# Loading the next tile's x between the output blocks of this one, and handing staging buffers out from a free list

## The chip, the cores and the metric

The kernel runs on all 8 cores of one Trainium2 chip. Each core computes one of the 8 batch elements with the same program and its own input; the cores exchange nothing. The metric is the time of the slowest core in device microseconds (us).

## The reference

Two layers of a conditioned trunk over x of 4096 rows and 1024 columns in f32 for each batch element. `ada_mod` turns the conditioning vector c into shift, scale and gate of each of six sub-layers, with a 1024 x 3072 matrix each.

```python
for l in range(DEPTH):                      # 2 layers
    shift, scale, gate = ada_mod(c, w_ada[l, 0], b_ada[l, 0])
    h = rmsnorm(x, norm_g[l, 0]) * (1.0 + scale) + shift
    x = x + 0.5 * gate * swiglu(h, w_ff1[l, 0], w_ff3[l, 0], w_ff2[l, 0])   # D_FF = 2816
    ...  # shift, scale, gate and h of sub-layer 1
    z = h @ w_in[l]                         # 1024 x 4104
    # columns of z: retention q, k, v, gate (4 heads of 128), with rotary on q and k;
    # mLSTM q and k (causal conv of width 4, silu), v, output gate, input and forget gates
    y_ret = silu(r_g) * head_norm(retention_chunkwise(rq, rk, rv))
    y_ml = head_norm(sigmoid(m_o) * mlstm_chunkwise(mq, mk, mv, i_pre, f_pre))
    x = x + gate * (concat([y_ret, y_ml]) @ w_out[l])
    ...  # sub-layer 2: a second SwiGLU as above
return rmsnorm(x, g_final)
```

## The kernel before

A core goes through its 4096 rows in four tiles of T = 1024 rows (`ti` 0 to 3). The tile lies in SBUF with features on the partitions as `xT` (128 x 8 x 1024, f32). Dependencies of `xT` are kept for each feature group `kc` and each half of 512 columns, `XB[kc][s]`, not for each block of 128 rows. For a tile the order of the program is: `load_x`, `rotary_tables`, and for each of two layers `ffn(l, 0)`, `mixer(l)`, `ffn(l, 1)`; then `store_out`. A helper (`Prog`) records the instructions of each engine in program order and puts a semaphore wait in front of an instruction that reads or overwrites what another engine or a DMA has to finish first. Each engine then works through its own list in order. All DMAs are issued by SP (SyncE), in order: a DMA whose buffer isn't free yet holds up those behind it in the list.

Staging. Weights, x and output all pass through three buffers `stg0` to `stg2` of 128 x 2048 f32, handed out in rotation (`_w["st"]`). `wload` issues a DMA into the next of them, and `wcast` turns the weights to bf16 in one of six `wbf` buffers, on ACT two times in three and on POOL the third. A staging buffer can be overwritten when its last reader is done.

Tile boundary. `store_out` normalises `xT` (`rms_stats` on ACT and PE, then 16 multiplications on DVE), and for each block of 128 rows does two groups of four 128 x 128 f32 transposes on PE (L240) into a PSUM bank each, copies one bank with DVE (L266) and one with ACT (L264) into a staging buffer, and issues a DMA of 0.5 MB to `out`. `load_x` of the next tile is the reverse: a DMA of 0.5 MB of x into a staging buffer, two groups of four transposes, two copies into `xT`. Both use three PSUM banks in rotation (`nbank4`). `rotary_tables` follows, with a DMA of the positions into `cosT`, a chain of instructions on DVE and two on ACT, and then the first norm of the tile.

Conditioning. `mods_piece(idx, pi)` loads 1 MB of `w_ada` into a staging buffer, and multiplies straight from there on PE (f32, 128 x 256, tile names `ps<-stg,small`), so here the reader that frees the buffer is PE. 24 such pieces (`mods_gen([0, 1])`) run ahead of tile 0. The other 48 run in tile 0 alone, in the background: 36 in the mixer of layer 0 and 12 in that of layer 1. `run_chunks`, which steps the generators of the chunkwise recurrences of two heads, advances the generator `BGR` by one piece every sixth step:

```python
            _bgc[0] += 1
            if BGR[0] is not None and _bgc[0] % 6 == 0:
                next(BGR[0], None)
```

A mixer has four such stretches of `run_chunks`: retention pairs 0 and 1, then mLSTM pairs 0 and 1. Between them weights are loaded and projected: q and k of retention pair 1 (2 loads); v, output gate, gates, q and k ahead of mLSTM pair 0 (7 loads); q and k of mLSTM pair 1 (2 loads).

Of the kernel before, what the change touches and what calls it, by code (L numbers as in the profile page):

```python
# [13 lines left out]
D = 1024  # L14
# [4 lines left out]
T = 1024  # L19
NS = T // 512  # L20
NCH = T // 128
KC = 8
# [185 lines left out]
def build(nt_run=SEQ // T, stage=7):  # L208
# [3 lines left out]
    x_d = dram("x", [SEQ, D], F32)  # L212
# [15 lines left out]
    def mark(name):  # L228
        PH.append((name, P.cnt["dve"]))
    P.phases = PH  # L230

    def sb(shape, dt, name=None):
        _n[0] += 1
        return nc.alloc_sbuf_tensor(name or f"t{_n[0]}", list(shape), dt).ap()

    def mm(out, lhsT, rhs, start, stop, r, w):
        P.op("pe", lambda e: e.matmul(out, lhsT, rhs, start=start, stop=stop), r, w)  # L237

    def tr(out, in_, ident, r, w):
        P.op("pe", lambda e: e.transpose(out, in_, ident), r, w)  # L240
# [9 lines left out]
    def tt(eng, out, a, b, op, r, w):  # L250
        P.op(eng, lambda e: e.tensor_tensor(out, a, b, op), r, w)  # L251

    def ts(eng, out, a, s1, s2, op0, op1, r, w):
        if s2 is None:
            P.op(eng, lambda e: e.tensor_scalar(out, a, s1, None, op0), r, w)  # L255
        else:
            P.op(eng, lambda e: e.tensor_scalar(out, a, s1, s2, op0, op1), r, w)  # L257

    def stt(out, a, scalar, b, op0, op1, r, w):
        P.op("dve", lambda e: e.scalar_tensor_tensor(out, a, scalar, b, op0, op1), r, w)  # L260

    def cp(eng, out, in_, r, w):
        if eng == "act":
            P.op("act", lambda e: e.activation(out, in_, AF.Copy), r, w)  # L264
        else:
            P.op(eng, lambda e: e.tensor_copy(out, in_), r, w)  # L266
# [4 lines left out]
    def dma(key, out, in_, r, w):  # L271
        P.dma(key, lambda e: e.dma_start(out=out, in_=in_), r, w)
# [5 lines left out]
    identf = CON[:, 0:128]; maskT = CON[:, 128:256]; onesf = CON[:, 256:384]  # L278
# [34 lines left out]
        b = (4, 5, 6, 0)[_ro[0]]  # L313
        return PSB[b], PB[b]

    from collections import deque
    _pfree = deque(range(8))

    def pget():
        b = _pfree.popleft()  # L320
        return PSB[b], PB[b], b

    def pput(b):
        _pfree.append(b)
# [3 lines left out]
    def nbank4():  # L328
        _pi[0] = (_pi[0] + 1) % 3
        return PSB[_pi[0]], PB[_pi[0]]  # L330

    xT = sb([128, KC, T], F32, "xT")
    XB = [[P.buf(f"x{k}_{s}") for s in range(NS)] for k in range(KC)]
# [17 lines left out]
    NST, NBF = 3, 6  # L351
    STG = [sb([128, 2048], F32, f"stg{i}") for i in range(NST)]; BSTG = [P.buf(f"stg{i}") for i in range(NST)]
    WBF = [sb([128, 2048], BF16, f"wbf{i}") for i in range(NBF)]; BWBF = [P.buf(f"wbf{i}") for i in range(NBF)]
    _w = {"st": 0, "bf": 0, "ce": 0}

    def wload(src, a, b):
        i = _w["st"]; _w["st"] = (i + 1) % NST
        v = STG[i][:, 0:a * b].rearrange("p (a b) -> p a b", a=a)
        dma(f"stg{i}", v, src, [], [BSTG[i]])
        return v, BSTG[i]  # L360

    def wbf(a, b):
        i = _w["bf"]; _w["bf"] = (i + 1) % NBF
        return WBF[i][:, 0:a * b].rearrange("p (a b) -> p a b", a=a), BWBF[i]
# [10 lines left out]
    def wpiece(src, a, b):  # L375
        sv, sbuf_ = wload(src, a, b)
        bv, bbuf = wbf(a, b)
        wcast(bv, sv, [sbuf_], [bbuf])
        return bv, bbuf
# [3 lines left out]
    act(scT, cT, AF.Silu, [Bvec], [Bsm])  # L383
    ROWS = [sb([1, 256], F32, f"rows{i}") for i in range(1)]; BROWS = [P.buf(f"rows{i}") for i in range(1)]

    def mods_piece(idx, pi):
        l, s_ = divmod(idx, 3)
        wsrc = wada_d[l, s_].rearrange("(kc p) f -> p kc f", p=128)
        sv, sbf = wload(wsrc[:, :, pi * 256:(pi + 1) * 256], KC, 256)
        ps, pb, ib = pget()  # L390
        for kc in range(KC):
            mm(ps[0:1, 0:256], scT[:, kc:kc + 1], sv[:, kc, :], kc == 0, kc == KC - 1, [sbf, Bsm], [pb])
        rw_, brw_ = ROWS[0], BROWS[0]
        cp("dve", rw_, ps[0:1, 0:256], [pb], [brw_])
        for jj in range(2):
            mm(ps[:, 256 + jj:257 + jj], rw_[0:1, jj * 128:(jj + 1) * 128], onesf[0:1, 0:1], True, True,
               [brw_, Bcon], [pb])
        cp("dve", MODS[:, idx, pi * 2:pi * 2 + 2], ps[:, 256:258], [pb], [BMOD[idx]])
        pput(ib)

    def mods_gen(idxs):
        for idx in idxs:
            for pi in range(12):
                mods_piece(idx, pi)
                yield
            mods_finish(idx)

    def mods_finish(idx):
        s_ = idx % 3
        tt("dve", MODS[:, idx, 0:24], MODS[:, idx, 0:24], bada[:, idx * 24:(idx + 1) * 24], ALU.add,  # L410
           [BMOD[idx], Bvec], [BMOD[idx]])
        stt(MODS[:, idx, 24:32], MODS[:, idx, 8:16], 1.0, normg[:, idx * 8:(idx + 1) * 8], ALU.add, ALU.mult,
            [BMOD[idx], Bvec], [BMOD[idx]])
        ts("dve", MODS[:, idx, 32:40], MODS[:, idx, 16:24], 0.5 if s_ != 1 else 1.0, None, ALU.mult, None,
           [BMOD[idx]], [BMOD[idx]])

    for _ in mods_gen([0, 1]):
        pass
# [40 lines left out]
    WCB = sb([128, 32], F32, "wcb"); BWCB = P.buf("wcb")  # L459
    WCS = sb([32, 128], F32, "wcs"); BWCS = P.buf("wcs")  # L460

    def stg_slot():
        i = _w["st"]; _w["st"] = (i + 1) % NST
        return i, STG[i][:, 0:D], BSTG[i]

    def load_x(ti):
        for blk in range(NCH):
            si, xin, bxin = stg_slot()
            dma(f"stg{si}", xin, x_d[ti * T + blk * 128: ti * T + (blk + 1) * 128, :], [], [bxin])
            for k4 in range(2):  # L470
                ps, pb = nbank4()
                for q in range(4):
                    kc = k4 * 4 + q
                    tr(ps[:, q * 128:(q + 1) * 128], xin[:, kc * 128:(kc + 1) * 128], identf,
                       [bxin, Bcon], [pb])
                dst = xT[:, k4 * 4:(k4 + 1) * 4, blk * 128:(blk + 1) * 128]
                wb = [XB[k4 * 4 + q][blk // 4] for q in range(4)]
                cp("act" if (blk + k4) % 2 else "dve", dst, ps.rearrange("p (a b) -> p a b", a=4), [pb], wb)

    def rotary_tables(ti):  # L480
        A, BA = BIG[0][:, 0:T], BBIG[0]
# [17 lines left out]
    def rms_stats(s):  # L499
        for kc in range(KC):  # L500
            sq, bsq = nsc()
            act(sq, xT[:, kc, s * 512:(s + 1) * 512], AF.Square, [XB[kc][s]], [bsq])
            mm(PSB[7], onesf, sq, kc == 0, kc == KC - 1, [Bcon, bsq], [PB[7]])
        ln, bln = nsc()
        act(ln, PSB[7], AF.Ln, [PB[7]], [bln], bias=EPS, scale=1.0 / D)
        act(RSTD[s % 2], ln, AF.Exp, [bln], [BRSTD[s % 2]], scale=-0.5)
        return RSTD[s % 2], BRSTD[s % 2]
# [381 lines left out]
    def mixer(l, ti):  # L889
# [4 lines left out]
        if ti == 0:  # L894
            BGR[0] = mods_gen([2, 3, 4] if l == 0 else [5])
# [29 lines left out]
    def store_out(ti, final):  # L925
        rsl = []
        for s in range(NS):
            if final:
                rs, brs = rms_stats(s)
            for kc in range(KC):  # L930
                xs = xT[:, kc, s * 512:(s + 1) * 512]
                if final:
                    stt(xs, xs, gfin[:, kc:kc + 1], rs, ALU.mult, ALU.mult, [XB[kc][s], Bvec, brs], [XB[kc][s]])
        for blk in range(NCH):
            s = blk // 4
            si, xo, bxo = stg_slot()
            for k4 in range(2):
                ps, pb = nbank4()
                for q in range(4):
                    kc = k4 * 4 + q  # L940
                    tr(ps[:, q * 128:(q + 1) * 128], xT[:, kc, blk * 128:(blk + 1) * 128], identf,
                       [XB[kc][s], Bcon], [pb])
                cp("act" if k4 else "dve", xo[:, k4 * 512:(k4 + 1) * 512], ps, [pb], [bxo])
            dma(f"stg{si}", out_d[ti * T + blk * 128: ti * T + (blk + 1) * 128, :], xo, [bxo], [])

    for ti in range(nt_run):
        mark(f"t{ti}.load")
        load_x(ti)
        rotary_tables(ti)
        st = 0  # L950
        for l in range(2):
            for sub in range(3):
                st += 1
                if st > stage:
                    break
                if sub == 0:
                    ffn(l, 0, ti)
                elif sub == 1:
                    mixer(l, ti)
                else:  # L960
                    ffn(l, 1, ti)
        mark(f"t{ti}.store")
        store_out(ti, final=(stage >= 7))
# [26 lines left out]
```

How the kernel before makes its waits and increments, by code:

```python
        def do_wait(engobj, k, v):  # L111
            if k.startswith("D:"):
                engobj.wait_ge(dsem[k[2:]], v)
            else:
                engobj.wait_ge(sems[k][(v - 1) // EPOCH], (v - 1) % EPOCH + 1)
# [1 line left out]
        def run(engname, engobj):  # L117
            i = 0
            for fn, waits, dkey in self.ops[engname]:
                for k, v in waits:
                    do_wait(engobj, k, v)
                ins = fn(engobj)
                if dkey is not None:
                    ins.then_inc(dsem[dkey], 16)
                else:
                    i += 1
                    ins.then_inc(sems[engname][(i - 1) // EPOCH], 1)
            if engname == "sp":
                for k, v in self.dcnt.items():
                    engobj.wait_ge(dsem[k], v)
                for e in CENG:
                    v = self.cnt[e]
                    if v:
                        engobj.wait_ge(sems[e][(v - 1) // EPOCH], (v - 1) % EPOCH + 1)
```

## Time and profile before

| what | value |
|---|---|
| profiled execution, time | 8692.07 us |
| its span on the slowest core (core 4) | 8690.5 us |
| spans of the eight cores | 8652.0 to 8690.5 us |
| runs shown | 8695.29, 8698.3, 9459.11, 9478.67 us, median 9078.7 us |
| PE, DVE, ACT, POOL busy | 77%, 49%, 35%, 12% of the span |
| DMA | 840.88 MB, mean 97 GB/s |
| mean granted TensorE clock | 0.875 of full speed |

The profiled execution is described by its slowest core. Its time is 1.6 us over its span. The median stands between two clusters of runs and is the time of none; the profile is of an execution like the two near 8697 us. The time of an execution like that one is what is compared here.

### The profile page before, as it was taken

To read this page: it belongs to the slowest core of one execution; us is meant where nothing else is said; L and a number is where in the kernel's file an instruction comes from. 1 tells how busy PE (TensorE), PEld (TensorE's weight loads), DVE (VectorE), ACT (ScalarE), POOL (GpSimd) and SP (SyncE) were. 2 spreads that over 40 slices of the span, in tenths; PEclk is the share of its full clock that TensorE was granted. 3 is DMA by queue.
4 is the path that set the end of the run, shared out by engine and by line. 5 is a ranking of instruction groups with operands and counts; after the bars stand their busy time and mean duration, and the time that the engine had idled before them with its cause. 6 is when DMAs were issued, how large, how long until landed. Compare 5 with 4: busy or idle time off the path is not lost.

```text
span 8690.5 us, 111034 instructions; the slowest of 8 cores (8652.0 to 8690.5 us)
## 1 busy us (share of the span) xinstructions
PE 6672.5 (77%) x31700; PEld 3163.8 (36%) x32152; DVE 4284.6 (49%) x9420; ACT 3012.2 (35%) x5669; POOL 1060.9 (12%) x853
## 2 busy tenths in 40 slices
PE   6977688875978759876788757897587875988568
PEld 2333233442333423343333433334233342334333
DVE  2533455435545355544555445553554535554455
ACT  1232333334233342334323344324433244233442
POOL 1011011110101200111101211102010020111110
PEclk8988799986989769997899878998698986999689
DMA  5444333441433314333233322342133431433223
GB/s 173 139 86 99 103 125 122 92 93 49 140 105 112 59 44 146 117 73 49 97 127 123 67 45 101 123 126 45 59 127 104 126 49 54 136 117 83 49 79 106
DMA packets 649643, 840.88 MB, mean 97 GB/s; under 512 B 21600, under 2 KB 586976, under 8 KB 649056
## 3 DMA queue, kind: packets, MB, share of 16 engines
q1 hardware_dynamic: 649056, 833.76, 34.3%
q8 instruction: 282, 4.62, 0.2%
q14 instruction: 305, 2.50, 0.1%
HBM read 816.93 MB, written 16.78 MB: 96 GB/s over the span
## 4 chain that ended last, share of the span: by engine, by line
PE 60%; DVE 18%; issue 10%; ACT 6%; DMA 3%; POOL 1%; DVEq 1%; ACTq 0%; SPq 0%; POOLq 0%
PE ps L237 59%; DVE xT L260 6%; DVE sc L260 3%; ACT wbf L264 1%; DVE gT L251 1%; DVE sc L251 1%; POOL hT L257 1%; ACT st L248 1%; DMA stg<-w_in 1%; DVE f L260 1%; PE ps L240 1%; ACT big L264 1%; DVE sc L255 1%; DVEq L115 1%; ACT sc L248 1%
## 5 line engine op out<-in xcount | busy, mean ns | idle before, releaser
L237 PE MATMUL ps<-hT,wbf 128*128 128x512 bf16 x14032 | 3291.1, 387 | 237.4 <-ACT big L264 95.4
L237 PEld LDWEIGHTS ps<-hT,wbf 128*128 128x128 bf16 x14336 | 1419.8, 99 | 2001.2 <-issue 396.2
L260 DVE SCALAR_TENSOR_TENSOR xT<-ps,mods,xT 128x512 f32<-128x512 f32 x2944 | 2008.9, 743 | 227.4 <-PE ps L237 227.0
L237 PE MATMUL ps<-gT,wbf 128*128 128x512 bf16 x5508 | 1437.7, 378 | 271.4 <-DVE xT L260 256.0
L248 ACT ACTIVATE sc<-ps 128x512 f32<-128x512 f32 x760 | 452.4, 597 | 2696.7 <-PE ps L237 2684.8
L251 DVE TENSOR_TENSOR gT<-sc,ps 128x512 bf16<-128x512 f32 x704 | 484.6, 688 | 1670.9 <-PE ps L237 1582.8
L264 ACT ACTIVATE wbf<-stg 128x2048 bf16<-128x2048 f32 (+2 forms) x571 | 904.3, 1604 | 366.6 <-PE ps L237 295.5
L266 POOL CAST wbf<-stg 128x2048 bf16<-128x2048 f32 (+1 forms) x221 | 413.7, 1872 | 4237.4 <-PE ps L237 4049.0
L237 PEld LDWEIGHTS ps<-gT,wbf 128*128 128x128 bf16 x5632 | 496.8, 97 | 1105.7 <-issue 630.0
L237 PE MATMUL ps<-sc,con 128*128 128x512 f32 x896 | 466.1, 680 | 317.9 <-ACT sc L248 317.9
L237 PE MATMUL ps<-wbf,hT 128*128 128x256 bf16 (+1 forms) x5120 | 529.7, 264 | 99.1 <-ACT wbf L264 62.5
L251 DVE TENSOR_TENSOR sc<-xT,rstd 128x512 f32<-128x512 f32 x384 | 259.3, 736 | 556.3 <-PE ps L237 275.9
L237 PEld LDWEIGHTS ps<-wbf,hT 128*128 128x128 bf16 x5120 | 448.1, 102 | 184.5 <-issue 116.1
L257 POOL TENSOR_SCALAR hT<-sc,mods 128x512 bf16<-128x512 f32 x192 | 277.2, 1456 | 1534.0 <-DVE sc L251 1314.2
L237 PEld LDWEIGHTS ps<-sc,con 128*128 128x128 f32 x896 | 193.7, 221 | 577.2 <-issue 574.7
L237 PE MATMUL ps<-vtm,sct 128*128 128x129 bf16 (+1 forms) x512 | 128.6, 258 | 320.8 <-DVE sct L251 210.9
L248 ACT ACTIVATE sc<-xT 128x512 f32<-128x512 f32 x448 | 263.9, 622 | 259.3 <-PE ps L237 221.9
L260 DVE SCALAR_TENSOR_TENSOR sc<-big,vec,sc 128x512 f32<-128x512 f32 x384 | 296.3, 772 | 40.8 <-DVE sc L260 0.9
L237 PE MATMUL ps<-stg,small 128*1 128x256 f32 x1152 | 296.0, 416 | 12.7 <-DMA stg<-w_ada 12.3
L251 DVE TENSOR_TENSOR sc<-ps,cosT 128x512 f32<-128x512 f32 x128 | 88.5, 691 | 436.2 <-PE ps L237 337.8
L237 PE MATMUL ps<-yT,wbf 128*128 128x512 bf16 x1000 | 250.6, 410 | 62.4 <-ACT wbf L248 61.5
L240 PE MATMUL ps<-identb,ytm 128*128 128x128 bf16 x512 | 117.2, 274 | 175.1 <-DVE ytm L257 138.8
(129 smaller groups left out, 4488.8 us busy)
## 6 DMA issues: line engine op xcount, KB each, us to landing
stg<-w_ff SPq DMA_DIRECT2D x528, 1024.0 KB, 6.4
stg<-w_in SPq DMA_DIRECT2D x128, 1024.0 KB, 13.2
stg<-w_ada SPq DMA_DIRECT2D x72, 1024.0 KB, 6.0
stg<-w_out SPq DMA_DIRECT2D x32, 1024.0 KB, 5.0
stg<-x SPq DMA_DIRECT2D x32, 512.0 KB, 4.7
out<-stg SPq DMA_DIRECT2D x32, 512.0 KB, 2.9
cosT<-pos SPq DMA_DIRECT2D x4, 512.0 KB, 6.1
con<-consts SPq DMA_DIRECT2D x1, 705.0 KB, 6.1
```

Source lines behind the costliest of these rows:

```text
L115: engobj.wait_ge(sems[k][(v - 1) // EPOCH], (v - 1) % EPOCH + 1)
L237: P.op("pe", lambda e: e.matmul(out, lhsT, rhs, start=start, stop=stop), r, w)
L240: P.op("pe", lambda e: e.transpose(out, in_, ident), r, w)
L248: P.op("act", lambda e: e.activation(out, in_, func, **kw), r, w)
L251: P.op(eng, lambda e: e.tensor_tensor(out, a, b, op), r, w)
L255: P.op(eng, lambda e: e.tensor_scalar(out, a, s1, None, op0), r, w)
L257: P.op(eng, lambda e: e.tensor_scalar(out, a, s1, s2, op0, op1), r, w)
L260: P.op("dve", lambda e: e.scalar_tensor_tensor(out, a, scalar, b, op0, op1), r, w)
L264: P.op("act", lambda e: e.activation(out, in_, AF.Copy), r, w)
L266: P.op(eng, lambda e: e.tensor_copy(out, in_), r, w)
```

## The change

The rotation over the staging buffers becomes a free list, `_sfree`. An ordinary weight load takes a buffer from its head and puts it back at its end at once, which is the same rotation. Conditioning pieces and x blocks are split into a load and a use; the load of piece or block n + 1 is put in the program ahead of the use of n, and the buffer goes back to the list only after its use. For tiles 1 to 3 `load_x` is gone: `store_out` alternates, for each block, output transposes and DMA with the load's transposes of the same block of the next tile.

```diff
+    _sfree = deque(range(NST))
-    def wload(src, a, b):
-        i = _w["st"]; _w["st"] = (i + 1) % NST
+    def wload(src, a, b, hold=False):
+        i = _sfree.popleft()
         v = STG[i][:, 0:a * b].rearrange("p (a b) -> p a b", a=a)
         dma(f"stg{i}", v, src, [], [BSTG[i]])
+        if hold:
+            return v, BSTG[i], i
+        _sfree.append(i)
         return v, BSTG[i]
+    def stg_put(i):
+        _sfree.append(i)
...
-    def mods_piece(idx, pi):
+    def mods_load(idx, pi):
...
+        return wload(wsrc[:, :, pi * 256:(pi + 1) * 256], KC, 256, hold=True)
+    def mods_piece(idx, pi, ld):
+        sv, sbf, si = ld
         ps, pb, ib = pget()
         for kc in range(KC):
             mm(ps[0:1, 0:256], scT[:, kc:kc + 1], sv[:, kc, :], kc == 0, kc == KC - 1, [sbf, Bsm], [pb])
+        stg_put(si)
...
     def mods_gen(idxs):
-        for idx in idxs:
-            for pi in range(12):
-                mods_piece(idx, pi)
-                yield
-            mods_finish(idx)
+        todo = [(idx, pi) for idx in idxs for pi in range(12)]
+        ld = mods_load(*todo[0])
+        for n, (idx, pi) in enumerate(todo):
+            nld = mods_load(*todo[n + 1]) if n + 1 < len(todo) else None
+            mods_piece(idx, pi, ld)
+            ld = nld
+            if pi == 11:
+                mods_finish(idx)
+            yield
...
+    def load_dma(ti, blk):
+        i = _sfree.popleft()
+        xin = STG[i][:, 0:D]
+        dma(f"stg{i}", xin, x_d[ti * T + blk * 128: ti * T + (blk + 1) * 128, :], [], [BSTG[i]])
+        return xin, BSTG[i], i
+    def load_blk(blk, ld):
+        xin, bxin, si = ld
...
+        stg_put(si)
     def load_x(ti):
+        ld = load_dma(ti, 0)
         for blk in range(NCH):
+            nld = load_dma(ti, blk + 1) if blk + 1 < NCH else None
+            load_blk(blk, ld)
+            ld = nld
... (in store_out, after the final norm)
+        nxt_t = ti + 1 if (ti + 1 < nt_run) else None
+        ld = load_dma(nxt_t, 0) if nxt_t is not None else None
         for blk in range(NCH):
             s = blk // 4
-            si, xo, bxo = stg_slot()
+            nld = load_dma(nxt_t, blk + 1) if (nxt_t is not None and blk + 1 < NCH) else None
+            si = _sfree.popleft()
+            xo, bxo = STG[si][:, 0:D], BSTG[si]
...
             dma(f"stg{si}", out_d[ti * T + blk * 128: ti * T + (blk + 1) * 128, :], xo, [bxo], [])
+            stg_put(si)
+            if nxt_t is not None:
+                load_blk(blk, ld)
+                ld = nld
     for ti in range(nt_run):
-        load_x(ti)
+        if ti == 0:
+            load_x(ti)
```

## Rows read from the trace of the kernel before

**Rows 1.** The page: busy time of each engine; shares of the chain that ended last.

```profile
PE 6672.5 (77%) x31700; PEld 3163.8 (36%) x32152; DVE 4284.6 (49%) x9420; ACT 3012.2 (35%) x5669; POOL 1060.9 (12%) x853
...
PE 60%; DVE 18%; issue 10%; ACT 6%; DMA 3%; POOL 1%; DVEq 1%; ACTq 0%; SPq 0%; POOLq 0%
```

**Rows 2.** Windows, three tile boundaries: us, busy (count) by engine, clock, DMA share, GB/s.

```profile
2449.50:2486.60 37.10, 21.15 (x116) 19.04 (x116) 10.70 (x17) 9.56 (x16) 0.00 (x0) 0.69 0.76 247
4526.20:4561.90 35.70, 19.80 (x116) 17.19 (x116) 10.78 (x18) 9.54 (x16) 0.00 (x0) 0.79 0.78 264
6597.60:6635.90 38.30, 20.41 (x116) 17.32 (x116) 10.95 (x18) 9.56 (x16) 0.00 (x0) 0.72 0.73 251
```

**Rows 3.** Windows inside the first boundary: while blocks are stored; then to the first load's transposes.

```profile
2449.50:2462.20 12.70, 9.11 (x52) 8.05 (x52) 5.40 (x9) 4.78 (x8) 0.00 (x0) 0.77 0.74 288
2462.20:2469.50 7.30, 0.04 (x1) 0.07 (x2) 0.00 (x0) 0.00 (x0) 0.00 (x0) 0.50 0.93 239
```

**Rows 4.** Timeline of the first boundary: start, us, engine, line, count, idle before it.

```profile
2449.47 1.28 DVE L266 COPY stg<-ps 128x512 f32<-128x512 f32 x2
...
2450.30 6.26 PE L240 MATMUL ps<-con,xT 128*128 128x128 f32 x32 [6.40 <-DVE stg L266]
2450.93 11.16 SPq L272 DMA_DIRECT2D out<-stg  x8
2451.54 0.60 ACT L264 ACTIVATE stg<-ps 128x512 f32<-128x512 f32 x1 [0.69 <-PE ps L240]
...
2462.18 18.93 SPq L272 DMA_DIRECT2D stg<-x  x8
...
2481.22 0.38 SPq L272 DMA_DIRECT2D cosT<-pos  x1
...
2486.61 0.68 DVE L266 CAST big<-cosT 128x1024 f32<-128x1024 int32 x1
```

**Rows 5.** The page's DMA issues: count, KB of one, median us from issue to landing.

```profile
stg<-w_in SPq DMA_DIRECT2D x128, 1024.0 KB, 13.2
stg<-w_ada SPq DMA_DIRECT2D x72, 1024.0 KB, 6.0
...
stg<-x SPq DMA_DIRECT2D x32, 512.0 KB, 4.7
out<-stg SPq DMA_DIRECT2D x32, 512.0 KB, 2.9
cosT<-pos SPq DMA_DIRECT2D x4, 512.0 KB, 6.1
```

**Rows 6.** Waits of SP: waiting and releasing instruction, us, times, longest.

```profile
SPq L115 <- PE ps L237: 585.8, 72, 38.6
```

**Rows 7.** Timeline of tile 0, layer 0, from retention pair 0 to pair 1.

```profile
624.28 10.09 SPq L272 DMA_DIRECT2D stg<-w_in  x2
...
638.79 0.37 SPq L272 DMA_DIRECT2D stg<-w_ada  x1
...
642.80 10.48 PE L237 MATMUL ps<-hT,wbf 128*128 128x512 bf16 x39 [2.64 <-ACT wbf L264]
```

**Rows 8.** The same from retention pair 1 to the mLSTM projections.

```profile
736.48 39.91 SPq L272 DMA_DIRECT2D stg<-w_in  x7
...
742.36 0.37 SPq L272 DMA_DIRECT2D stg<-w_in  x1
...
756.91 15.92 PE L237 MATMUL ps<-wbf,hT 128*128 128x256 bf16 x120 [5.06 <-ACT wbf L264]
```

**Rows 9.** The same from mLSTM pair 0 to pair 1.

```profile
938.27 6.44 SPq L272 DMA_DIRECT2D stg<-w_in  x2
...
952.48 6.89 SPq L272 DMA_DIRECT2D stg<-w_ada  x2
...
959.44 5.55 PE L237 MATMUL ps<-hT,wbf 128*128 128x512 bf16 x15 [5.82 <-ACT wbf L264]
```

**Rows 10.** Tile 0, layer 1, from retention pair 0 to pair 1.

```profile
1802.57 6.39 SPq L272 DMA_DIRECT2D stg<-w_in  x2
```

More of the change, by code:

```diff
@@ L1 @@
 import math
+from collections import deque
 import numpy as np
@@ L314, in nro @@
         return PSB[b], PB[b]
-    from collections import deque
     _pfree = deque(range(8))
@@ L384, in build @@
     ROWS = [sb([1, 256], F32, f"rows{i}") for i in range(1)]; BROWS = [P.buf(f"rows{i}") for i in range(1)]
-    def mods_piece(idx, pi):
+    def mods_load(idx, pi):
         l, s_ = divmod(idx, 3)
         wsrc = wada_d[l, s_].rearrange("(kc p) f -> p kc f", p=128)
-        sv, sbf = wload(wsrc[:, :, pi * 256:(pi + 1) * 256], KC, 256)
+        return wload(wsrc[:, :, pi * 256:(pi + 1) * 256], KC, 256, hold=True)
+    def mods_piece(idx, pi, ld):
+        sv, sbf, si = ld
         ps, pb, ib = pget()
@@ L460, in build @@
     WCS = sb([32, 128], F32, "wcs"); BWCS = P.buf("wcs")
-    def stg_slot():
-        i = _w["st"]; _w["st"] = (i + 1) % NST
-        return i, STG[i][:, 0:D], BSTG[i]
+    def load_dma(ti, blk):
[5 more added lines that the diff above has]
+        xin, bxin, si = ld
+        for k4 in range(2):
+            ps, pb = nbank4()
+            for q in range(4):
+                kc = k4 * 4 + q
+                tr(ps[:, q * 128:(q + 1) * 128], xin[:, kc * 128:(kc + 1) * 128], identf, [bxin, Bcon], [pb])
+            dst = xT[:, k4 * 4:(k4 + 1) * 4, blk * 128:(blk + 1) * 128]
+            wb = [XB[k4 * 4 + q][blk // 4] for q in range(4)]
+            cp("act" if (blk + k4) % 2 else "dve", dst, ps.rearrange("p (a b) -> p a b", a=4), [pb], wb)
+        stg_put(si)
     def load_x(ti):
+        ld = load_dma(ti, 0)
         for blk in range(NCH):
[L468 to L478, printed above, removed]
+            nld = load_dma(ti, blk + 1) if blk + 1 < NCH else None
+            load_blk(blk, ld)
+            ld = nld
     def rotary_tables(ti):
```

## The prediction

> **What bounds the kernel now.** I read the page first. PE is busy for 77% of the span and carries 60% of the chain that ended last; DMA carries 3% of that chain [rows 1]. The reader should see that a change that only moves transfers can work on a few per cent at most. Then I asked for the stretches that the change touches. The first is the tile boundary: from the first copy of an output block to the start of the rotary tables it takes 37.1, 35.7 and 38.3 us, 111.1 us together, of which PE works 61.4 [rows 2]. That is 1.3% of the span: even a boundary that cost nothing beyond PE's busy time would bring 50 us, 0.6%. The second is tile 0's mixers, where conditioning pieces share the three staging buffers with the projections' weights. There PE waits for a cast of just-landed weights at each change of stage: 2.64, 5.06 and 5.82 us in the rows shown [rows 7 to 9].
>
> **Part 1, conditioning pieces ahead of tile 0 (24) and within a stretch of chunks: nothing.** SP isn't tied to the place where PE uses the data. It waits only until a buffer is free: 72 times it waited for PE's f32 multiplications, once for each of the 72 pieces [rows 6]. With three buffers in rotation the load of piece n + 3 goes out when piece n is done. I followed the free list by hand: with loads 0 and 1 out, use 0 gives its buffer to the end, load 2 takes the third, load 3 takes the one of use 0. That is the same rotation and the same order in SP's list, so 0 us. The Trainium skill (Trainium Kernel Development and Optimization, Best Practices) says to double-buffer so that DMA overlaps compute. By it this part should gain; the row shows a rotation that is already three deep, so I give it no gain.
>
> **Part 2, conditioning pieces at a change of stage: a loss.** Here the order in SP's list does change. The generator stops with piece n + 1 already asked for and its buffer held, where before it stopped with nothing asked for. So that w_ada load stands ahead of the weights of the next stage, and each weight load takes the buffer, and so the issue time, of one place later. In tile 0 there are four such changes of stage with the generator alive (three in layer 0, one in layer 1).
> - Retention pair 0 to 1, layer 0: the q load goes from 624.28 to the second place, 624.28 + 10.09 - 0.37 = 634.00, and k from there to 638.79 [rows 7]. q is 9.7 us later and k 4.8; q was the one waited for, and lands behind less. I take 8 us.
> - To the mLSTM projections: 736.48 to 742.36, 5.9 us [rows 8]. I take 6. Behind it, five more loads go through two free buffers where they had three; the cover is the projection of 15.9 us and the gates' stage, against a landing of 13.2 us [rows 5, 8]. If that cover fails, 2 us more.
> - mLSTM pair 0 to 1: q from 938.27 to 938.27 + 6.44 - 0.37 = 944.34, 6.1 us, k from there to 952.48, 8.1 us [rows 9]. I take 7.
> - Layer 1, retention pair 0 to 1: 1802.57 to 1808.59, 6.0 us [rows 10]. I take 6.
>
> Sum 8 + 6 + 7 + 6 = 27 us. All of it lies on the path, as PE already waits for these casts. The low end: if not the issue but the transfers in flight set the landing, each place costs about what the extra piece takes, less one queue's overlap, some 4 us against 6.0 for a lone piece [rows 5], 16 us together. The high end: 10 us each, the largest shift of an issue, 40 us. At the end of each mixer the held buffer costs nothing: the output weights are cast tens of us later.
>
> **Part 3, the boundary: a small gain, three times.** Before, eight output blocks go out in 12.7 us [rows 3], nothing runs on PE for 7.3 us until the first x lands (DMA share 0.93 at 239 GB/s, three loads in flight) [rows 3], and the load takes the rest. Removed: those 7.3 us, as x blocks 0 and 1 are now asked for before the final norm, with free buffers. Added: two chains that tie blocks together.
>
> First, PE and copies. `XB` is kept for halves, so the output transposes of block b + 1 wait until the x copies of block b are in `xT`. A group of four transposes starts at 2450.30 and its copy at 2451.54, 1.24 us later, and takes 0.60 on ACT, 0.64 on DVE (1.28 for two) [rows 4]. Two groups overlap: the order is output a, output b, load a, load b. Load b starts some 0.75 us after load a (a group of four at 6.26/32 us each is 0.78) [rows 4]; its copy is done 0.75 + 1.24 + 0.6 = 2.6 us after load a started; output b of the next block then starts, and load a of the next block 0.75 us later. Period: 3.3 us a block.
>
> Second, the buffers. With two held for x, only one is left for output. The list gives: x load b + 1 takes the buffer of output b - 1, so SP waits until that output has landed (2.9 us), then the load lands (4.7 us) [rows 5], then load b + 1's groups run and output b + 2's copies end 4.3 us after load a started (2.55 + 1.24 + 0.6). Three blocks take 0.1 + 2.9 + 0.1 + 4.7 + 0.3 + 4.3 = 12.4 us, 4.1 us a block. The Trainium skill (DMA: Bandwidth & Descriptors, Anatomy of one DMA) says that DMA engines do not wait on semaphores: the wait stands on the issuing sequencer before dispatch. So the waiting x load also holds back the output behind it in SP's list; rows of SP in order show the same.
>
> Starting from output 0's last copy (call it zero; 1.4 us after the first copy, as before) the two chains together give output 3 at 12.2, output 4 at 15.6, output 5 at 19.0, output 6 at 24.4 and output 7 at 27.7 us. The last x copies are in at 29.3. Then what is late next: the positions' DMA stands behind output 7 in SP's list. Before, it was issued at 2481.22, 5.4 us before the tables start [rows 4], and its landing was covered. Now it goes out at 27.7 + 0.5 and lands 5.5 us on (at most 5.4 in this place before, 6.1 in the median [rows 5]), at 33.7, and the tables start there: 1.4 + 33.7 = 35.1 us after the first copy, against (37.1 + 35.7 + 38.3)/3 = 37.0 before [rows 2]. Gain 1.9 us a boundary, 6 us for three. A check by bytes: eight outputs and six x blocks of 0.52 MB are 7.3 MB, at 264 GB/s [rows 2] 28 us.
>
> Bounds. If the DMA chain never bites, output 7 is out after 7 x 3.3 = 23.1, the tables start 1.4 + 23.1 + 5 = 29.5 us after the first copy, gain 7.5 each, 22 us. If an x block takes 6.1 us, as the positions' transfer of the same size does [rows 5], two turns of the chain cost 2.8 us more, and the tables wait 0.5 + 6.1: 1.4 + 30.5 + 6.6 = 38.5, a loss of 1.5 each, 5 us. I stay at 6 us, as SP's outputs went out 1.5 us apart before (11.16 us for eight [rows 4]) and landed in 2.9.
>
> **Part 4, the rest: nothing.** `load_x` of tile 0 keeps its order. The last tile stores as before. The instructions are as many. The next feed-forward's first weights are cast before the boundary; its second set, issued after the positions, has a whole group of matmuls to land.
>
> **Sum.** 8692.07 + 27 - 6 = 8713 us, against the profiled execution's 8692.07 (span 8690.5). The median of the runs shown, 9078.7, lies between two clusters; my number is for an execution like the profiled one, whose like are the runs at 8695.29 and 8698.3. Two per cent, about what a measurement of this kernel can tell from no change, is 174 us.
>
> **The rivals.**
> - *The loss is there and outweighs the gain* (forecast): 8713, between 8692 + 16 - 22 = 8686 and 8692 + 40 + 5 = 8737. For it: PE waits at exactly the casts that are moved back. Chance 0.55.
> - *The boundary gives its full gain, and the pieces cost little*: 8692 - 22 + 16 = 8686, and with part 2 at nothing 8670. For it: DMA is busy only 0.73 to 0.78 of the boundary [rows 2]. Against: only one buffer is left for output. Chance 0.25.
> - *The change doesn't do what it says*: SP was ahead already, the held buffer's place is made up by shorter queues, and the boundary only trades its 7.3 us for the late positions: 8692, give or take 10. Chance 0.12.
> - *Slower, by one mechanism at the boundary*: the dependence through `XB` makes the groups strictly serial. A group, its copy and the way back take 1.24 + 0.64 + 0.13 (a DVE copy ends at 2450.16 by half of the 1.28, PE starts at 2450.30) = 2.0 us; 32 groups take 64 us instead of 37, plus 5 for the positions, 3 x 32 = 96 us, with part 2 8692 + 96 + 27 = 8815. It decides against the change from a period of 4.2 us a block on ((37.0 - 1.4 - 6.0)/7). Against: two independent groups follow each other on PE. Chance 0.08.
>
> **How the numbers follow.** The predicted time is the forecast's, 8713. The range takes in its bounds, the second rival's end with part 2 at nothing (8670), and some 0.2% by which executions differ (8695.29 and 8698.3 stand 3 and 6 us above the profiled one; the cores of one execution spread over 38): 8660 to 8765. All cases but the last, which is at 1.4%, lie within 1%, so faster by over 2% 0.02, within 2% 0.95, slower by over 2% 0.03, the latter for serial groups together with slower landings.
>
> **What the changed profile would show.** Part 1: the 24 pieces ahead of tile 0 as before. Part 2: at the four changes of stage a w_ada load where the first w_in load stood, and longer waits of PE for casts, about 8 instead of 2.6 and 12 instead of 5.8. Part 3: x loads and outputs alternate on SP some 4 us a block apart from block 2 on, SP waits for landed outputs, DVE waits for the positions ahead of the tables, and the stretch of [rows 2] is 35 us. The prediction would be wrong if the weights landed sooner after their later issue, if the stretch grew beyond 40 us, or if the granted clock moved: PE's 6672.5 busy us turn 1% of clock into some 50 us.

## The result, and the profile after

The changed kernel stands at 1.0067 of the kernel before, 95% interval 1.0038 to 1.0096: slower by about 58 us (0.0067 x 8697), between 33 and 83, and within the 2% that count as the same. The forecast was 21 us slower (1.0024). The medians of all runs, 9042.49 (9 runs) against 8980.1 us (12 runs), mix in executions in which one die or both ran at a lower granted clock, so below I compare cores at 0.868 of full speed or more; where an *end* of a kernel is given, it is the slowest core of a die whose four cores all did. The changed kernel's ends lie at 8734 to 8783 us, median 8758 (10 dies).

The spans of the changed kernel's profiled execution; I read core 4:

```profile
core 4: 8731.3 us, clock 0.871
core 5: 8736.1 us, clock 0.871
core 6: 8736.7 us, clock 0.871
core 7: 8750.1 us, clock 0.871
```

The first step was a table by stage. SP's list runs through the whole program in order, so the first issue of each group of loads marks a stage. Each entry is the time between two such marks, in us, as the median over 8 cores of the kernel before and 4 of the changed one:

| stage | before | changed | difference |
|---|---|---|---|
| mixer layer 0, tile 0 | 622.0 | 638.7 | +16.7 |
| mixer layer 1, tile 0 | 509.2 | 515.7 | +6.5 |
| boundary 1 (first output to first weights behind the positions) | 29.5 | 41.4 | +11.9 |
| boundary 2 | 28.5 | 40.4 | +11.9 |
| boundary 3 | 29.5 | 40.4 | +10.9 |
| both mixers of tiles 1 to 3, sum | 2659.4 | 2659.3 | -0.1 |

So 23 us come from the conditioning pieces and 35 us from the boundaries, together the 58. No other stage differs by more than 4 us.

Windows over the three boundaries of the changed kernel, core 4, from the first output copy to the start of the rotary tables, as in [rows 2]:

```profile
2458.70:2506.80 48.10, 24.88 (x116) 19.52 (x116) 10.80 (x18) 9.44 (x16) 0.00 (x0) 0.61 0.56 168
4540.80:4588.20 47.40, 24.92 (x116) 19.75 (x116) 10.94 (x18) 9.45 (x16) 0.00 (x0) 0.61 0.58 173
6629.40:6676.10 46.70, 24.88 (x116) 20.02 (x116) 10.93 (x17) 9.45 (x16) 0.00 (x0) 0.61 0.56 174
```

The forecast was 35.1 us. The same 116 matmuls run in each; the DMA engines are busy 0.56 of the time at 168 to 174 GB/s, where they were busy 0.73 to 0.78 at 247 to 264 [rows 2]. A stage that moves the same bytes in more time with idler DMA engines has transfers that wait for something.

The timeline of SP in the first boundary says for what (core 4; to be read against the two blocks of eight in [rows 4]):

```profile
2460.15 0.34 SPq L273 DMA_DIRECT2D out<-stg  x1
2462.84 0.33 SPq L273 DMA_DIRECT2D stg<-x  x1
2463.35 0.34 SPq L273 DMA_DIRECT2D out<-stg  x1
2468.46 0.33 SPq L273 DMA_DIRECT2D stg<-x  x1
2468.88 0.39 SPq L273 DMA_DIRECT2D out<-stg  x1
2474.44 0.33 SPq L273 DMA_DIRECT2D stg<-x  x1
...
2491.60 0.33 SPq L273 DMA_DIRECT2D stg<-x  x1
2492.02 8.92 SPq L273 DMA_DIRECT2D out<-stg  x2
2501.03 0.38 SPq L273 DMA_DIRECT2D cosT<-pos  x1
```

Each x load is followed by an output 0.42 to 0.51 us later, and then nothing is issued for 5.1 us or more. The first output has no x load ahead of it, and the next issue stands only 2.7 us behind it. SP's own waits in this window (waiting, releasing, us, times, longest), and the page's landings of the changed kernel, core 4, against [rows 5]:

```profile
SPq L114 <- DMA out<-stg: 28.5, 7, 5.1
```

```profile
stg<-x SPq DMA_DIRECT2D x32, 512.0 KB, 4.3
out<-stg SPq DMA_DIRECT2D x32, 512.0 KB, 5.1
cosT<-pos SPq DMA_DIRECT2D x4, 512.0 KB, 5.7
```

SP spends 28.5 us waiting for landed outputs, and the median output lands in 5.1 us where it took 2.9. The end of the boundary, in DVE's timeline of core 4 (start, us, what, idle before it and what ended it):

```profile
2499.15 0.69 DVE L267 COPY stg<-ps 128x512 f32<-128x512 f32 x1 [7.22 <-DMA out<-stg]
2501.25 0.69 DVE L267 COPY xT<-ps 128x512 f32<-128x512 f32 x1 [1.41 <-PE ps L241]
2506.80 0.69 DVE L267 CAST big<-cosT 128x1024 f32<-128x1024 int32 x1 [4.86 <-DMA cosT<-pos]
```

The copy for the last output waits 7.2 us for the output before it, as it was given that one's buffer, and then the tables wait 4.9 us for the positions, which stand behind the last output.

At a change of stage in tile 0, retention pair 0 to 1, the timeline of core 4 against [rows 7]:

```profile
608.80 0.37 SPq L273 DMA_DIRECT2D stg<-w_ada  x1
...
616.67 5.15 SPq L273 DMA_DIRECT2D stg<-w_in  x2
617.76 3.61 PE L238 MATMUL ps<-stg,small 128*1 128x256 f32 x16
...
632.57 30.34 PE L238 MATMUL ps<-hT,wbf 128*128 128x512 bf16 x125 [9.74 <-ACT wbf L265]
```

PE is through with its last piece's long multiplications at 621.4 (617.76 + 3.61). It then waits 9.74 us for the cast of q, where it waited 2.64 before. From mLSTM pair 0 to 1, against [rows 9], the larger wait is on the second of the two weights:

```profile
939.65 8.46 SPq L273 DMA_DIRECT2D stg<-w_in  x2
...
951.22 5.08 PE L238 MATMUL ps<-hT,wbf 128*128 128x512 bf16 x15 [2.33 <-ACT wbf L265]
964.41 7.71 PE L238 MATMUL ps<-hT,wbf 128*128 128x512 bf16 x24 [8.11 <-ACT wbf L265]
```

### The profile page after: what moved, and what is told of

Read it like the earlier page. It is cut to its first block, busy times and chain, and to the rows that moved or that the text cites. A ratio compares the mean times of both kernels' runs of the same rounds, so it can differ in the third digit from the quotient of the medians.

```text
span 9052.0 us, 111444 instructions; the slowest of 8 cores (8731.3 to 9052.0 us)
## 1 busy us (share of the span) xinstructions
PE 7111.5 (79%) x32152; PEld 3265.8 (36%) x32152; DVE 4287.5 (47%) x9420; ACT 3015.5 (33%) x5669; POOL 1061.7 (12%) x853
## 4 chain that ended last, share of the span: by engine, by line
PE 65%; DVE 15%; issue 9%; ACT 6%; DMA 3%; POOL 1%; DVEq 1%; ACTq 0%; SPq 0%; POOLq 0%
PE ps L238 64%; DVE xT L261 4%; DVE sc L261 3%; DMA stg<-w_in 1%; ACT wbf L265 1%; ACT st L249 1%; POOL hT L258 1%; DVE f L261 1%; DMA out<-stg 1%; DVE sc L252 1%; DVE gT L252 1%; ACT big L265 1%; PE ps L241 1%; DVE sc L256 1%; ACT L249 1%
## 5 line engine op out<-in xcount | busy, mean ns | idle before, releaser
L238 PE MATMUL ps<-hT,wbf 128*128 128x512 bf16 x14336 | 3524.6, 405 | 220.9 <-ACT big L265 89.4
L238 PEld LDWEIGHTS ps<-hT,wbf 128*128 128x128 bf16 x14336 | 1466.0, 103 | 2160.8 <-issue 1039.7
L238 PE MATMUL ps<-gT,wbf 128*128 128x512 bf16 x5632 | 1534.7, 395 | 187.6 <-DVE xT L261 169.3
L238 PE MATMUL ps<-sc,con 128*128 128x512 f32 x896 | 491.4, 711 | 332.1 <-ACT sc L249 332.1
L238 PE MATMUL ps<-wbf,hT 128*128 128x256 bf16 (+1 forms) x5120 | 552.8, 270 | 113.3 <-ACT wbf L265 60.0
L238 PE MATMUL ps<-stg,small 128*1 128x256 f32 x1152 | 339.2, 461 | 12.9 <-DMA stg<-w_ada 12.5
## 6 DMA issues: line engine op xcount, KB each, us to landing
stg<-w_in SPq DMA_DIRECT2D x128, 1024.0 KB, 14.2
```

## The experiments

**Each part alone.** `e1_boundary_alone` is the changed kernel with the pieces as before; `e2_pieces_alone` has the pieces as changed and the boundary as before:

```diff
 e2, against the changed kernel
-        nxt_t = ti + 1 if (ti + 1 < nt_run) else None
-        ld = load_dma(nxt_t, 0) if nxt_t is not None else None
         for blk in range(NCH):
...
             stg_put(si)
-            if nxt_t is not None:
-                load_blk(blk, ld)
-                ld = nld
...
-        if ti == 0:
-            load_x(ti)
+        load_x(ti)
```

> The boundary as changed, the conditioning pieces as before. Theory A (the boundary costs about 11 us three times, because on SP each x load waits for the output before the last to land, the next output stands behind that x load, and the two transfers share the DMA engines): from the first output's issue to the end of the positions' issue about 40.5 us as in the changed kernel (29.5 before), tile 0's mixers as before (about 622 and 509 us), in all some 35 us over the kernel before. Rival B (the pieces are the whole loss): boundaries near 30 us, total as before.

> The conditioning pieces as changed, the boundary as before. Theory A: tile 0's mixer of layer 0 about 16 us and that of layer 1 about 6 us longer than before (622 and 509), boundaries as before (29.5), in all some 23 us over the kernel before. Rival B (what the longer mixers show is a lower granted clock and no wait): the mixers are as before here, total within 5 us of before.

| stage | before | e1 | e2 |
|---|---|---|---|
| mixer layer 0, tile 0 | 622.0 | 611.3 | 644.3 |
| mixer layer 1, tile 0 | 509.2 | 510.3 | 517.0 |
| boundaries 1, 2, 3 | 29.5, 28.5, 29.5 | 39.4, 38.7, 38.6 | 29.4, 30.5, 30.1 |
| end, median (dies) | 8706 (7), in this comparison | 8729 (8) | 8731 (7) |

The two parts are separate, and by stage they add up: 29 us from the boundaries of e1, 22 + 8 = 30 us from the mixers of e2, against the 58. That a mixer grew by a lower clock alone (rival B) falls: e2 has the longer mixers at a clock of 0.873 and e1 doesn't have them. The first mixer varies from core to core, 607 to 633 us in the kernel before and 631 to 654 in e2, so a single core's value proves little. The ends say +22 and +25, together 47 us, so each part is known to some 10 us and no better.

**What sets the boundary's period.** Three runs, each one edit away from the changed kernel. `e3_output_ahead` exchanges two issues on SP:

```diff
-            nld = load_dma(nxt_t, blk + 1) if (nxt_t is not None and blk + 1 < NCH) else None
             si = _sfree.popleft()
...
             stg_put(si)
+            nld = load_dma(nxt_t, blk + 1) if (nxt_t is not None and blk + 1 < NCH) else None
```

> The changed kernel, with x load b+1 put behind output b in SP's list. Now outputs all go through one buffer and x through the other two. Theory A (SP's list and landings set the period): no output waits for an x load's buffer; an output waits for the landing of the one before it, 2.9 to 4 us, and for its copies, about 1.5 us, so a period of 4.4 to 5.5 us a block against 5.7 in the changed kernel, and 32 to 39 us from first output to positions. Rival C (the dependence between transposes and copies through halves of xT sets the period): unchanged at 5.7 us a block and 40.5 us.

`e4_blocks_apart` keeps the dependencies of `xT` per block:

```diff
-    XB = [[P.buf(f"x{k}_{s}") for s in range(NS)] for k in range(KC)]
+    XB = [[tuple(P.buf(f"x{k}_{s}_{b}") for b in range(4)) for s in range(NS)] for k in range(KC)]
...
-            wb = [XB[k4 * 4 + q][blk // 4] for q in range(4)]
+            wb = [XB[k4 * 4 + q][blk // 4][blk % 4] for q in range(4)]
...
-                       [XB[kc][s], Bcon], [pb])
+                       [XB[kc][s][blk % 4], Bcon], [pb])
```

> The changed kernel, with the dependencies of xT kept for each block of 128 rows, so that output transposes of a block no longer wait for the x copies of the block before. SP's list is unchanged. Theory A (SP's list and landings set the period): no change, 5.7 us a block and about 40.5 us from first output to positions. Rival C (the dependence through halves sets it): the period falls towards what the buffers allow, under 4.5 us a block, the stretch to about 32 us.

`e5_small_x` cuts the bytes of the x loads of tiles 1 to 3, and leaves all instructions as they are:

```diff
-        dma(f"stg{i}", xin, x_d[ti * T + blk * 128: ti * T + (blk + 1) * 128, :], [], [BSTG[i]])
+        nw = D if ti == 0 else 8
+        dma(f"stg{i}", xin[:, 0:nw], x_d[ti * T + blk * 128: ti * T + (blk + 1) * 128, 0:nw], [], [BSTG[i]])
```

> The changed kernel with the x loads of tiles 1 to 3 cut to 8 of their 1024 columns (the rest of the block is whatever the buffer held; all else runs as before). SP's list, its waits and the instructions of the other engines are as in the changed kernel. Theory A (an output lands in 5.3 us and not in 2.9 because it shares the DMA engines with the x load issued 0.4 us ahead of it, and the x load behind it waits for that landing): outputs land in about 2.9 us again, the period falls from 5.7 to 3.3 to 3.6 us a block, and first output to positions from 40.5 to about 26 us. Rival D (SP's alternation of waits costs by itself, whatever is in flight): the period stays above 5 us.

The boundaries came to 37.8, 37.8 and 35.0 us in e3 (at a granted clock near 0.77, so its total is left out), to 39.6, 41.6 and 40.3 in e4, and to 25.9, 26.4 and 25.3 in e5 (e4 took 8763 us and e5 8722, one execution each). e4 is the changed kernel's 41.4, 40.4, 40.4 again: the dependence between transposes and copies, to which I had given a period of its own and a rival, costs nothing here. In e5 an output lands in 2.7 us in the median, and the boundaries come out even shorter than the forecast had them for 2.9 us (27.7 + 0.5 = 28.2 us from the first output to the positions). SP's timeline in e5, core 4:

```profile
2469.08 0.33 SPq L273 DMA_DIRECT2D stg<-x  x1
2469.73 0.34 SPq L273 DMA_DIRECT2D out<-stg  x1
2472.43 0.33 SPq L273 DMA_DIRECT2D stg<-x  x1
2472.84 0.39 SPq L273 DMA_DIRECT2D out<-stg  x1
2475.57 0.33 SPq L273 DMA_DIRECT2D stg<-x  x1
```

The same pairs in the same order, with the same waits, now 3.1 to 3.4 us apart where they were 5.5 to 6.0; the landing of an output is the gap from an output to the next x load, 2.7 us here and 5.1 to 5.6 above. So a pair costs one landing of an output plus 0.4 us, and that landing doubles when 0.5 MB of x is under way just ahead of it. In e3 the output goes first, with the x load 0.5 us behind it (core 4):

```profile
2521.11 0.34 SPq L273 DMA_DIRECT2D out<-stg  x1
2521.61 0.33 SPq L273 DMA_DIRECT2D stg<-x  x1
2526.29 0.34 SPq L273 DMA_DIRECT2D out<-stg  x1
```

Its outputs land in 3.2 us in the median over the cores, so an x load behind an output costs it little. Yet outputs leave 5.2 us apart: they share one buffer, and its next copies, some 1.5 us, start only when the last output has landed. Exchanging the two puts the wait elsewhere.

**More buffers.** `e6_half_buffers` is e1 with each staging buffer used as two of one block each while a boundary runs, with dependencies of their own, and x asked for two blocks ahead:

```diff
+    HST = [STG[i][:, h * D:(h + 1) * D] for h in range(2) for i in range(NST)]
+    BHST = [P.buf(f"hst{j}") for j in range(2 * NST)]
+    _hfree = deque(range(2 * NST))
...
-        ld = load_dma(nxt_t, 0) if nxt_t is not None else None
+        halves_open()
+        lds = deque(load_dma(nxt_t, b) for b in range(2)) if nxt_t is not None else None
...
-            si = _sfree.popleft()
-            xo, bxo = STG[si][:, 0:D], BSTG[si]
+            if nxt_t is not None and blk + 2 < NCH:
+                lds.append(load_dma(nxt_t, blk + 2))
+            si = _hfree.popleft()
+            xo, bxo = HST[si], BHST[si]
```

> The boundary alternating as in the change, pieces as in the kernel before, and each staging buffer split into two halves of one block each while a boundary runs, so that there are six; x is asked for two blocks ahead. Theory A (one output buffer and the waits it puts at the head of SP's list are the loss): no x load waits for an output just issued, the period is what PE, its copies and the DMA engines allow, 3.3 to 3.8 us a block, first output to positions 24 to 28 us against 29.5 before and 39 with one buffer; the positions still come late, so the total is within 10 us of before. Rival E (alternating reads and writes of 0.5 MB is slow by itself): the period stays above 4.5 us and the total 20 us or more over before.

SP's timeline in e6, and its waits over that boundary, core 4:

```profile
2444.98 0.34 SPq L273 DMA_DIRECT2D out<-stg  x1
2445.37 0.43 SPq L273 DMA_DIRECT2D stg<-x  x1
2448.19 0.34 SPq L273 DMA_DIRECT2D out<-stg  x1
2448.62 0.38 SPq L273 DMA_DIRECT2D stg<-x  x1
2451.53 0.34 SPq L273 DMA_DIRECT2D out<-stg  x1
```

```profile
SPq L114 <- DMA out<-stg: 2.7, 3, 1.3
```

SP's wait for landed outputs falls from 28.5 to 2.7 us, the period to 3.1, and the boundaries to 22.2, 23.6 and 23.7 us, 5 to 7 less than before the change. Outputs beside x loads still land late, in up to 6.0 us in this boundary, but with six buffers hardly anything waits for them. Alternating is not slow by itself (rival E). The ratio of whole runs was 0.9995 with an interval from 0.988 to 1.011, too wide to say more; its ends have a median of 8687 us (9 dies) against 8699 (14), some 12 us less, where the three boundaries are 18 us shorter. In e6 the tables wait 4.0 to 5.5 us at each boundary for the positions, which they didn't before (core 4).

**The pieces.** `e7_two_ahead` doubles what is suspected, on top of e2:

```diff
-        ld = mods_load(*todo[0])
+        lds = deque(mods_load(*t) for t in todo[0:2])
         for n, (idx, pi) in enumerate(todo):
-            nld = mods_load(*todo[n + 1]) if n + 1 < len(todo) else None
-            mods_piece(idx, pi, ld)
-            ld = nld
+            if n + 2 < len(todo):
+                lds.append(mods_load(*todo[n + 2]))
+            mods_piece(idx, pi, lds.popleft())
```

> The conditioning pieces two ahead in place of one, boundary as before. Two buffers are held between stretches of chunks, one is left for the weights. Theory A (the held piece ahead of the weights is the loss): tile 0's mixers lose again at least as much as from none to one, layer 0 from 644 (one ahead) to 665 us or more, layer 1 from 517 to 523 or more, against 622 and 509 before. Rival B (chance of the execution or clock): layer 0 stays within 640 to 650.

The mixers of tile 0 took 707.7 and 527.1 us, against 644.3 and 517.0 with one ahead. The spans of e2 and e7 grew with them: the ends have a median of 8731 us (7 dies) and 8792 (3). PE's waits for casts in layer 0's mixer, core 0 of e2 and then core 0 of e7 (waiting, releasing, us, times, longest):

```profile
PE ps L238 <- ACT wbf L265: 42.2, 10, 14.2
...
PE ps L238 <- POOL wbf L267: 8.5, 2, 5.7
```

```profile
PE ps L238 <- ACT wbf L265: 63.5, 11, 14.3
...
PE ps L238 <- POOL wbf L267: 19.4, 2, 10.4
```

The second held buffer costs more than the first, 63 against 22 us in layer 0. The seven loads ahead of mLSTM pair 0 then go through a single buffer: those rows take 91.63 us from first to last on SP (core 0), 53.55 in the changed kernel (core 4) and 39.91 before [rows 8]. That is the largest part of the 63 us, not all of it.

Two reasons remained why a held piece delays the weights: their later issue, or its transfer on the DMA engines ahead of them. `e10_pieces_small` (on e2) and `e11_pieces_small_before` (on the kernel before) cut the transfer and keep the order; `CUT[0]` is true for the 48 background pieces alone:

```diff
-        dma(f"stg{i}", v, src, [], [BSTG[i]])
+        if CUT[0]:
+            dma(f"stg{i}", v[:, 0:1, :], src[:, 0:1, :], [], [BSTG[i]])
+        else:
+            dma(f"stg{i}", v, src, [], [BSTG[i]])
```

> Pieces asked for one ahead as in the change, boundary as before, and each of the 48 background pieces brings only the first of its eight row groups from w_ada (an eighth of the bytes; what it multiplies is otherwise what the buffer held). To be read against the kernel before with the same cut. Theory A (the weights of the next stage are issued one buffer later): the order and the buffers still shift, so layer 0's mixer in tile 0 is still some 15 to 22 us longer than with the pieces asked for one at a time, layer 1's 4 to 8. Rival F (the held piece's transfer ahead of the weights on the DMA engines is what delays them): with an eighth of the bytes the difference falls to 5 us or less.

> The kernel before with each of the 48 background pieces cut to the first of its eight row groups, as the control for the run above. Both theories: tile 0's mixers like before or a few us shorter (layer 0 at 600 to 622, layer 1 at 500 to 509), as PE never waited for a piece between stretches and only the weights' transfers get less company.

The mixers took 637.3 and 517.3 us in e10, 619.2 and 508.7 in e11: with an eighth of the bytes the held piece still costs 18 + 9 = 27 us, against 30 with all of them. It is the later issue; the transfer has some 3 us of it, which is within the cores' spread.

**What the boundary's end was worth.** `e8_tables_early` is the kernel before with the next tile's tables moved; `rotary_tables` keeps the positions' DMA and DVE's chain, and `rotary_sins` has the two sines:

```diff
     def store_out(ti, final):
         rsl = []
+        if ti + 1 < nt_run:
+            rotary_tables(ti + 1)
         for s in range(NS):
             if final:
                 rs, brs = rms_stats(s)
+                if s == NS - 1 and ti + 1 < nt_run:
+                    rotary_sins()
...
```

> The kernel before, with the rotary tables of the next tile built ahead of the final norm (their DMA on SP before the outputs, their chain on DVE while the norm's sums run, the two sines on ACT behind the norm's exponential). What the boundary's end showed: 13.5 us on DVE and ACT with PE idle between the last x copy and the first norm. If that is exposed as read, 3 x 13 = 39 us less than before. Rival: DVE and ACT work lands on the final norm's own path, and no more than 15 us are won.

The ratio was 0.9958, interval 0.9936 to 0.9981, 37 us less. At the last x block, core 0:

```profile
2479.61 0.60 ACT L264 ACTIVATE xT<-ps 128x512 f32<-128x512 f32 x1 [3.29 <-PE ps L240]
2480.11 2.17 ACT L248 ACTIVATE sc<-xT 128x512 f32<-128x512 f32 x4
2480.49 0.69 DVE L266 COPY xT<-ps 128x512 f32<-128x512 f32 x1 [4.33 <-PE ps L240]
2480.87 8.97 PE L237 MATMUL ps<-sc,con 128*128 128x512 f32 x16 [0.56 <-ACT sc L248]
```

The first norm's sums start on PE while the last copy still runs; the following feed-forwards are shorter by 13.7, 16.4 and 14.2 us.

`e9_halves_and_tables` is e6 and e8 together, and `e12_both_again` the same kernel once more.

> Half buffers at the boundary and the next tile's rotary tables ahead of the final norm, pieces as in the kernel before. The boundary alone came to 23 us from first output to positions against 29.5 before, and then waited for the positions; with these early nothing waits for them. Theory A: both gains add, (29.5 - 23) + 14.5 = 21 us a boundary, 63 us in all, ratio about 0.993 of the kernel before. Rival: the tables' gain and the shorter boundary overlap, 45 us or less, ratio 0.995 or more (the tables alone gave 0.9958).

> The same kernel as e9 (half buffers and early tables), once more, because no execution of the first had all eight cores at the higher granted clock. Its undisturbed dies ended at 8609 to 8650 us, against 8683 to 8727 for the kernel before beside them. If that holds for whole executions: 8610 to 8650 us, ratio 0.990 to 0.994. Rival: when both dies run undisturbed, the shorter boundaries cost clock, and the ratio is that of the tables alone, 0.996.

The ends of e9 have a median of 8617 us (4 dies) against 8701 (16) for the kernel before. Those of e12 have 8614 (5 dies) against 8695 (6); its profiled execution took 8602.52 us, its cores from 8562.4 to 8601.0, a little under the 8610 to 8650 expected. By the ends that is 81 to 85 us less than the kernel before, 0.991 of it, and more than the 63 expected. The boundaries of e12 are 21.9, 22.1 and 24.3 us, 19 less in all. What the sum of two gains had left out shows from each boundary's first output to the first matmul of the next norm's sums on PE, the three together (medians over the cores): 144.1 us before, 178.1 in the changed kernel, 121.9 in e6, 106.2 in e8 and 67.6 in e12. From the last x copy to that matmul it is 13.4 to 14.6 us before, 17 to 20 in e6, where the positions come late, and within 0.4 in e8 and e12. So e12 wins 76 us there, against 22 and 38 for the two parts: the positions' lateness, which e6 still paid, is gone too. No ratio with an interval was obtained for it, so the size of its gain rests on these ends and on that one execution. This is the fastest version here.

## Why the prediction was wrong

The direction and the class were right (slower, within 2%), the size wasn't: 21 us forecast, 58 measured, and 8713 stands 0.5% under the 8758 us of the changed kernel's ends, which the range to 8765 still holds.

- **Part 1, pieces ahead of tile 0: right.** The stage up to the first weights takes 143.0 us against 142.4, and layer 0's longer stretches of chunks, from their first piece to their last, take 75.6, 70.8 and 108.4 against 75.7, 70.1 and 107.1.
- **Part 2, pieces at a change of stage: right in mechanism and size.** 27 us were forecast; the changed kernel shows 23, e2 30, and e10 against e11 27. It holds place by place too: from PE's last piece of one stretch to its first of the next, the four changes of stage grew by 6.9, 7.7, 4.8 and 4.4 us (e2: 11.2, 8.2, 6.4 and 5.4), with 8, 6, 7 and 6 forecast. e10 also settles the low end that I had kept, a transfer's price instead of an issue's: it isn't that. PE's single wait grew about as forecast at the first change (9.7 us, with 8 named). From mLSTM pair 0 to 1, 12 us had been named; PE waited 2.3 us for q and 8.1 for k.
- **Part 3, the boundary: this step failed.** The forecast was a gain of 6 us; it is a loss of 35 (29 in e1). Two terms of the sum were too small. The first is the landing of an output, 2.9 us from [rows 5]. That median was of outputs that leave one behind another with no load among them. In the changed order each is issued 0.42 us behind an x load and lands in 5.1 to 5.6 us; e5, where the x load is a few KB, gives 2.7 us and a boundary of 26 us. With the landing doubled, the bound that decides is SP's own order, x load b + 1 waiting for output b - 1 and output b standing right behind it: one landing and 0.4 us for each block, 5.7 us, where I had 3.3 and 4.1. The sum had named this wait and, in the sentence on the Trainium skill (DMA: Bandwidth & Descriptors, Anatomy of one DMA), the place where it stands, and the trace agrees: SP waits 28.5 us there. But I carried it only through the chain of three blocks and its 4.1 us. The second is the last output, which I let follow after 3.3 us; the free list gives it the buffer of the one before, and its copy waits 7.2 us for that to land. On core 4, from the first output to the one before the last took 31.9 us with 24.4 forecast, the last came 8.6 us later with 3.3 forecast, and the tables 6.2 behind it with 6.0 forecast: 7.5 + 5.3 + 0.2 = 13.0 us, which is all of 48.1 - 35.1. This output before the last landed in 7.0 us here and in 5.6 in the median; why it takes longest is open.
- **The check by bytes was misread.** 7.3 MB in 28 us holds only if transfers overlap. With at most one x load and one output in flight, the engines ran at 168 to 174 GB/s instead of the 264 that the check took.
- **The positions come late: right.** The tables waited 4.9 us for them.
- **The dependence through halves of `xT`: wrong as a fear and as a period.** e4 shows no effect of it at 5.7 us a block; in e6, at 3.1 us, one can't tell it from PE's and the copies' own time.
- **The rival that ended on the other side** had the right place (a boundary over 40 us), too high a price (96 us for the three, against 35) and the wrong mechanism: not groups made serial, but transfers. Its way back of 0.13 us was read too short: half of the 1.28 us ends at 2450.11, which leaves 0.19 and 2.07 us a group, and changes nothing.

## What to carry to other kernels

A prefetch is worth no more than the buffers behind it: with in-order issue, a load that must wait for a buffer stops every transfer behind it, so count who will hold each buffer at each step, at the ends of loops too. Holding a buffer across a change of stage costs the next stage one place in the line even if the held data were asked for "early". And a landing time read from a stretch where one kind of transfer runs alone is no price for the same transfer beside another: take it from a stretch with the mixture that the change will make, or keep a bound well above it. Here it was twice the value.

## What the runs showed of the hardware

- An output of 0.5 MB landed in 2.7 us with a load of a few KB ahead of it (e5) and in 5.1 to 5.6 with 0.5 MB ahead of it (changed kernel), while the x load landed in 4.3 to 4.9. The two together move 1.05 MB in about 5.7 us, 184 GB/s, less than the 288 GB/s of the stretch in which outputs left back to back [rows 3]. The Trainium skill (Trainium Kernel Development and Optimization, Key Constraints) says that DMAs issued from the SP, ACT and POOL queues all run on the same 16 DMA engines and interleave. Here all are issued by SP, and the trace agrees as far as that goes: 2.7 us behind a few KB and 5.1 to 5.6 behind 0.5 MB.
- The order matters: with the x load 0.5 us behind the output, outputs landed in 3.2 us in the median (e3).
- With the longer boundary the mean granted clock in it fell to 0.61 from 0.69 to 0.79 [rows 2], and the same 116 matmuls took 24.9 us busy instead of 19.8 to 21.2. In the 43.7 us ahead of the first boundary, with PE busy for 32.8, it was 0.95; in the boundary's last 8 us, with PE busy for 1.1, it was 0.50, the lower of the clock's two levels (1.2 of 2.4 GHz). No run takes this apart, but it shows no time of its own: SP's waits in the boundary are for landed outputs, and the feed-forward behind took 263.1 us against 262.4.
